# Attention without a drain between head pairs, outputs and row sums by transposes

## What was changed

The loop over pairs has its first and last pass written out, so that a pass can finish the pass before: the last three steps' products and the last group's output are done within the first steps of the next pair, and only the last pair drains. The last pair leaves out the loads, chunks, units and row of a following pair. Outputs and sums are turned by eight transposes into two banks instead of eight fp32 products with a folding matrix and ones; VectorE adds the two halves of the outputs and sums the 128 partial sums of each row by two reductions. The maxima and the identity for their row are fp32r. The conditioning products move from step 12 of a group to step 3, ahead of the product that waits for the output copy. The units move from steps 4, 7, 10 and 13 of a group to 8, 11 and 14.

```diff
-        UNIT_STEP = {u // 4 * NS + 4 + 3 * (u % 4): u for u in range(UNITS)}
-        assert max(UNIT_STEP) < (GH - 1) * NS - AHEAD and S % RING == 0
+        UNIT_STEP = {u // 3 * NS + 8 + 3 * (u % 3): u for u in range(UNITS)}
+        assert UNIT_STEP[(GH - 1) * NS + 8] >= NC and S % RING == 0
...
-        mx, nm = sb("chunk_max", [P, TG, NC]), sb("neg_max", [P, TG])
+        mx, nm = sb("chunk_max", [P, TG, NC]), sb("neg_max", [P, TG], F32R)
+        ident_r = sb("ident_r", [P, P], F32R)
         OTs, rinv = t["kpeT"][:, 0:CH], sb("row_inv", [P, TG])
         sums = t["kpeT"][:, CH:2 * CH]
-        fold = sb("fold_hi_lo", [P, VH])
+        total, halves = sb("row_total", [P, TG]), sb("halves_sum", [P, TG, VH])
...
-        MOD_STEP, MOD_COL = 12, CH - 2
-        SUM_COL = TG * VH
-        assert H * GH == 6 * DK - M0 and MOD_COL >= SUM_COL + 2 * TG
+        MOD_STEP, MOD_COL = LAG, CH - 2
+        totals, halved = sem("a_totals"), sem("a_halves")
+        assert H * GH == 6 * DK - M0 and MOD_STEP < T_STEP
...
+        def behind(j, g):
+
+            return g >= 0 or not is_int(j) or j > 0
+
+        def over_pairs(eng, body):
+
+            body(0)
+            with eng.Fori(1, H // 2 - 1) as j:
+                body(j)
+            body(H // 2 - 1)
+
+        def within(j, steps, per):
+
+            return not is_int(j) or j * per + steps < H // 2 * per
...
-                last = nc.tensor.matmul(kv_ps[0:1, i * P:(i + 1) * P], nm[:, i:i + 1], t["ident"][:],
+                last = nc.tensor.matmul(kv_ps[0:1, i * P:(i + 1) * P], nm[:, i:i + 1], ident_r[:],
...
-            with pe.Fori(0, H // 2) as j:
+            def body(j):
...
-                def out_transposed(g):
-                    pe.wait_ge(o_copied, group_done(j, g))
-                    pe.wait_ge(mod_added, j * G + g + 1)
-                    pe.wait_ge(o_done, group_done(j, g - 1))
-                    pe.wait_ge(sums_copied, group_done(j, g))
-                    for i in range(TG):
-                        qs = slice(i * P, (i + 1) * P)
-                        nc.tensor.matmul(OT_ps[:, i * VH:(i + 1) * VH], OTs[:, qs], fold[:], start=True, stop=True)
-                        last = nc.tensor.matmul(OT_ps[:, SUM_COL + 2 * i:SUM_COL + 2 * i + 2], sums[:, qs], ones[:],
-                                                start=True, stop=True)
-                    last.then_inc(ot_done, 1)
-
...
                     scores(s)
-                    pe_chunk(pe, j, s + A0)
-                    if head_step in UNIT_STEP:
+                    if within(j, s + A0, S):
+                        pe_chunk(pe, j, s + A0)
+                    if head_step in UNIT_STEP and within(j, hl + 1, 2):
+                        if n == 8:
+                            pe.wait_ge(totals, j * G + g)
                         pe_unit(pe, UNIT_STEP[head_step], j * 2 + (hl + 1), kv_ps, 0)
-                    if n == NEG_ROW:
-                        issued = sum(at_step <= head_step for at_step in UNIT_STEP)
+                    if n == NEG_ROW and within(j, g + 1, G):
+                        issued = sum(at_step <= head_step for at_step in UNIT_STEP) if within(j, hl + 1, 2) else 0
                         pe_row(pe, j, g + 1, (j * 2 + (hl + 1)) * UNITS + issued)
                     if n == MOD_STEP:
                         pe.wait_ge(mod_loaded, (j * G + (g + 1)) * 16)
-                        if g == 0:
-                            pe.wait_ge(o_done, group_done(j, -1))
+                        pe.wait_ge(o_done, group_done(j, g - 2) if behind(j, g - 1) else 1)
                         for k in range(DK):
                             last = nc.tensor.matmul(OT_ps[:, MOD_COL:], wm[:, k, :], t["silu_cols"][:, :, k],
                                                     start=(k == 0), stop=(k == DK - 1))
                         last.then_inc(mod_done, 1)
-                    if s >= LAG:
-                        products(s - LAG)
-                    if n == T_STEP and g >= 1:
-                        out_transposed(g - 1)
-                for s in range(S - LAG, S):
-                    products(s)
-                out_transposed(G - 1)
+                    if behind(j, s - LAG):
+                        products(j, s - LAG)
+                    if n == T_STEP and behind(j, g - 1):
+                        pe.wait_ge(mod_added, j * G + g + 1)
+                        out_transposed(j, g - 1)
...
+            def out_transposed(j, g):
+                pe.wait_ge(sums_copied, group_done(j, g))
+                pe.wait_ge(row_copied, group_done(j, g + 1 if within(j, g + 1, G) else g))
+                for i in range(TG):
+                    qs = slice(i * P, (i + 1) * P)
+                    nc.tensor.transpose(kv_ps[:, qs], sums[:, qs], t["ident"][:])
+                pe.wait_ge(o_copied, group_done(j, g))
+                pe.wait_ge(o_done, group_done(j, g - 1))
+                for i in range(TG):
+                    qs = slice(i * P, (i + 1) * P)
+                    last = nc.tensor.transpose(OT_ps[:, qs], OTs[:, qs], t["ident"][:])
+                last.then_inc(ot_done, 1)
+
+            over_pairs(pe, body)
+            for s in range(S - LAG, S):
+                products(H // 2 - 1, s)
+            out_transposed(H // 2 - 1, G - 1)
...
+            def out_scaled(j, g):
+                dve.wait_ge(ot_done, group_done(j, g))
+                nc.vector.reduce_sum(total[:], kv_ps[:].rearrange("p (t k) -> p t k", t=TG), AX.X).then_inc(totals, 1)
+                nc.vector.reduce_sum(halves[:], OT_ps[:].rearrange("p (t b d) -> p t d b", t=TG, b=2), AX.X)\
+                    .then_inc(halved, 1)
+                dve.wait_ge(totals, j * G + g + 1)
+                nc.vector.reciprocal(rinv[:], total[:]).then_inc(inv_done, 1)
+                dve.wait_ge(inv_done, j * G + g + 1)
+                dve.wait_ge(halved, j * G + g + 1)
+                n = CT + (g % GH) * TG
+                dst = t["O"][:, n:n + TG, bass.ds((j * 2 + g // GH) * VH, VH)]
+                nc.vector.tensor_tensor(dst, halves[:], rinv[:].unsqueeze(2).broadcast_to([P, TG, VH]), ALU.mult)\
+                    .then_inc(o_done, 1)
```

More of the change, by code:

```diff
@@ L1051, in unit_parts, with pe_unit @@
                     vv[par][:, tiles, VH:])
-        def pe_unit(pe, u, heads, ps, behind):
+        def pe_unit(pe, u, heads, ps, ahead):
             if u == 0:
                 pe.wait_ge(w_loaded, heads * 16 + 16)
-            pe.wait_ge(unit_split, heads * UNITS + u + 1 - behind)
+            pe.wait_ge(unit_split, heads * UNITS + u + 1 - ahead)
             if u < NC:
@@ L1150, in _ @@
                 load_q(0, g, 0)
-            sync.wait_ge(constants, 9)
+            sync.wait_ge(constants, 8)
             load_mod(0, 0)
@@ L1156, in pair @@
                     sp.wait_ge(unit_done, (j * 2 + (hl + 1)) * UNITS)
-                    load_w(H - 1 if last and hl == 1 else j * 2 + (hl + 1))
+                    if not (last and hl == 1):
+                        load_w(j * 2 + (hl + 1))
                     for g in range(hl * GH + 2, hl * GH + GH + 2):
-                        load_q(j, g, min(2 * j + g // GH, H - 1) if is_int(j) else 2 * j + g // GH)
+                        if within(j, g, G):
+                            load_q(j, g, 2 * j + g // GH)
                         if not (last and g == G + 1):
@@ L1166, in _ @@
             pair(H // 2 - 1, last=True)
-            sp.wait_ge(q_loaded, 16 * (G * H // 2 + 2))
-            sp.wait_ge(w_loaded, 16 * (H + 1))
+            sp.wait_ge(q_loaded, 16 * (G * H // 2))
+            sp.wait_ge(w_loaded, 16 * H)
         @block.tensor
@@ L1177, in _ @@
                 pe_unit(pe, u, 0, first_ps[u % 4], min(u, 3))
-            pe.wait_ge(constants, 9)
+            pe.wait_ge(constants, 8)
             for s in range(A0):
@@ L1241, in _, with products @@
                         last.then_inc(mod_done, 1)
-                    if s >= LAG:
-                        products(s - LAG)
-                    if n == T_STEP and g >= 1:
-                        out_transposed(g - 1)
-                for s in range(S - LAG, S):
-                    products(s)
-                out_transposed(G - 1)
+                    if behind(j, s - LAG):
[3 more added lines that the diff above has]
+                        out_transposed(j, g - 1)
+            def products(j, s):
+                g, n = s // NS, s % NS
+                par = head_buffer(g)
+                pe.wait_ge(p_hi_done, done(j, s, S))
+                if n == 0:
+                    pe.wait_ge(o_copied, group_done(j, g - 1))
+                if g % GH == 0 and n % UV == 0:
+                    pe.wait_ge(unit_split, 1 + (j * 2 + g // GH) * UNITS + NC + n // UV + 1)
+                nc.tensor.matmul(O_ps[:], vv[par][:, n, :], phi[s % RING][:], start=(n == 0), stop=False)
+                pe.wait_ge(p_lo_done, done(j, s, S))
+                nc.tensor.matmul(O_ps[:], vv[par][:, n, :], plo[s % RING][:],
```

(66 more changed lines are left out.)

## The computation

```python
def attend(q_nope, q_pe, k_nope, k_pe, v):
    ...
    def block(args):
        qn_b, qp_b = args
        s = jnp.einsum('bqhd,bkhd->bhqk', qn_b, k_nope) + jnp.einsum('bqhr,bkr->bhqk', qp_b, k_pe)
        p = jax.nn.softmax(s.astype(jnp.float32) * scale, axis=-1).astype(v.dtype)
        return jnp.einsum('bhqk,bkhd->bqhd', p, v)
...
def adaln(cvec, w_mod, b_mod):
    m = jax.nn.silu(cvec) @ w_mod + b_mod
    return [t[:, None, :] for t in jnp.split(m, 6, axis=-1)]
```

## Baseline

| | before |
|---|---|
| time, median of 3 runs | 3034.62 us (3034.16 to 3034.88) |
| profiled execution | 3039.84 us, its span 3038.0 us |
| granted TensorE clock, mean | 0.927 |
| busy, share of the span: TensorE, VectorE, ScalarE, GpSimd | 89%, 60%, 48%, 41% |
| GpSimd, low half of the probabilities (L129) | 640 times, mean 1286 ns |
| VectorE, chunk maximum (L1095) and running sum (L1339) | 690 ns each |
| ScalarE, exponential (L1280) and high half (L1283) | 598 and 621 ns |
| TensorE idle before L1207, for the output copy of L1265 | 17.9 us in 24 waits, longest 0.8 us |
| a key unit (L1059) and a value unit (L1064) in a steady stretch | about 1.0 and 0.8 us from its first record to what follows |
| the conditioning products of a group (L1239), 16 records | 1.84 us; what follows starts 1.7 us after their first |
| transposes of 128x128 fp32 elsewhere (L1652) | 144 instructions, 144 records, mean 281 ns |

### One profiled run, no edit

How to read it: one execution, slowest core, us unless ns; L and a number is a source line. 1 busy time by engine, 2 the same in 40 slices (tenths; PEclk the granted TensorE clock), 3 DMA queues, 4 the chain that set the end, 5 groups by cost and what they waited for, 6 DMA issues and landing times. The chain is left out here.

```text
span 3038.0 us, 48585 instructions
## 1 busy us (share of the span) xinstructions
PE 2704.5 (89%) x14043; PEld 2168.7 (71%) x14043; DVE 1835.3 (60%) x3350; ACT 1472.2 (48%) x2641; POOL 1252.9 (41%) x1157
## 2 busy tenths in 40 slices
PE   6999697999999999999999979980489999999991
PEld 3899555577868786877787868870368888888880
DVE  2444324777767776777677744338846566565643
ACT  2444112477767776777677732221045444454432
POOL 0333300477767776777677723222011212212214
PEclk8999798799989999999999989985589999999995
DMA  6222300000000000000000033322067677676737
GB/s 201 69 66 71 108 1 24 21 20 21 20 22 20 21 20 22 20 21 20 22 20 21 20 119 112 118 99 56 0 193 205 163 193 194 160 211 173 179 103 271
DMA packets 252641, 259.77 MB, mean 86 GB/s; under 512 B 20848, under 2 KB 214496, under 8 KB 252192
## 3 DMA queue, kind: packets, MB, share of 16 engines
q1 hardware_dynamic: 231344, 207.66, 22.3%
q0 software_dynamic: 10752, 38.05, 6.1%
q10 hardware_dynamic: 10352, 11.81, 1.1%
HBM read 201.59 MB, written 56.07 MB: 85 GB/s over the span
## 5 line engine op out<-in xcount | busy, mean ns | idle before, releaser
L129 POOL TENSOR_TENSOR probT_lo<-probT,probT_hi 128x512 fp32r<-128x512 f32 x640 | 819.1, 1286 | 367.3 <-ACT probT_hi L1283 316.7
L1095 DVE TENSOR_REDUCE chunk_max<-A_ps 128x1 f32<-128x512 f32 x664 | 457.2, 690 | 276.5 <-PE A_ps L1087 253.4
L1280 ACT ACTIVATE probT<-S_ps 128x512 f32<-128x512 f32 x640 | 382.6, 598 | 295.2 <-PE S_ps L1195 260.0
L1339 DVE TENSOR_TENSOR sum_ps<-sum_ps,probT 128x512 f32<-128x512 f32 x608 | 419.6, 690 | 0.4
L1283 ACT CAST probT_hi<-probT 128x512 fp32r<-128x512 f32 x640 | 397.1, 621 | 20.4
L2003 POOL DMA_INDIRECT s_acc<-ys,idx x48 | 86.1, 1794 | 519.2 <-DVE ys L2117 519.2
L1207 PE MATMUL O_ps<-probT_hi,v_hi_lo 128*128 128x512 f32 x640 | 271.5, 424 | 20.7 <-ACT kpeT L1265 17.9
L1087 PE MATMUL A_ps<-k_hi,q_hi 96*128 96x512 f32 x664 | 271.9, 413 | 9.8 <-DVE k_lo L129 7.6
L1193 PE MATMUL S_ps<-q_hi,k_hi 97*128 97x512 f32 x640 | 263.0, 411 | 5.9 <-issue 5.3
L1209 PE MATMUL O_ps<-probT_lo,v_hi_lo 128*128 128x512 f32 x640 | 256.5, 401 | 4.0 <-POOL probT_lo L129 3.8
L1194 PE MATMUL S_ps<-q_lo,k_hi 96*128 96x512 f32 x640 | 258.1, 403 | 0.0
(11 more groups left out here) (341 smaller groups left out, 6159.4 us busy)
## 6 DMA issues: line engine op xcount, KB each, us to landing
w_piece<-in_w_e_gate SPq DMA_DIRECT2D x64, 512.0 KB, 6.2
w_piece<-in_w_e_up SPq DMA_DIRECT2D x64, 512.0 KB, 7.4
w_piece<-in_w_e_down SPq DMA_DIRECT2D x64, 512.0 KB, 6.6
kpeT<-in_w_mod SPq DMA_DIRECT2D x32, 512.0 KB, 4.2
s_rows<-row SPq DMA_DIRECT2D x18, 520.0 KB, 2.9
s_acc<-kpeT SPq DMA_DIRECT2D x18, 512.0 KB, 2.6
z<-s_acc SPq DMA_DIRECT2D x18, 512.0 KB, 7.3
wm<-in_w_mod SPq DMA_DIRECT2D x8, 1024.0 KB, 11.8
```

The lines of the kernel that those rows point to most:

```text
L129: return eng.tensor_tensor(lo, src, hi.bitcast(F32), ALU.subtract)
L1095: nc.vector.reduce_max(mx[:, i, c:c + 1], A_ps[s % 2][:], AX.X).then_inc(max_done, 1)
L1280: nc.scalar.activation(prob[s % RING][:], S_ps[s % 2][:], ACT.Exp, scale=SCALE).then_inc(exp_done, 1)
L1339: ins = nc.vector.tensor_tensor(sum_ps[:], sum_ps[:], prob[s % RING][:], ALU.add)
```

## Timing with the edit

New time over old: 0.9631, so faster.

The changed kernel takes 2925.2 us (median of four runs, 2921.0 to 2927.1) against 3034.8 us (four runs, 3034.2 to 3042.6): the ratio is 0.9631, 95% interval 0.9612 to 0.9651.

A forecast was written before the change was run, and what follows sets the result against it. The prediction took TensorE, at 1.39 us a step, to bound the latent tokens' attention, with GpSimd and VectorE just below. Its terms gave 88 us less 8 us for VectorE, 80 us off, so 2955 us, range 2935 to 2985.

The forecast's parts named there:

- The frame: Attention of the latent tokens: TensorE sets the pace at 1.39 us a step; savings count until GpSimd or VectorE binds.
- dropping the last group's score chunks: Last pair: the dropped chunks bring nothing, as GpSimd binds there.
- the price of the row: Maxima row on TensorE: falls from eight passes to four, 0.45 us in each of 32, 14 us.
- The transposes: Outputs and sums on TensorE: 1.70 us becomes 0.96 us for eight single transposes, 0.74 us x 32, 24 us.
- 8 us for VectorE: Taken off the gain: two reductions of 0.69 us a group, in a burst where a step leaves VectorE no slack.
- the forecast's net: Outputs and sums: 24 us from transposes less 8 us for VectorE's reductions, 16 us.
- The wait for the output copy: Within a pair, TensorE's 0.95 us wait for ScalarE's copy in 24 groups, filled by conditioning products, 22 us.
- The boundaries: Drains between pairs: some 6 us saved at each of three, 18 us; 2.5 us of issue at loop's end probably stays.
- The last pair: Last pair no longer prepares a head that doesn't exist: ten units of 0.9 us and a row, 10 us.
- The clock: Half clock after a pair's drain, counted within the some 6 us at each of three boundaries.
- The way to the slower side: After the conditioning products, crowding stalls TensorE over 2 us a group, half clock: about 120 us lost, 3065 us; slower 0.04.
- the 2.2 us forecast: VectorE's two added reductions in a group come in one burst of about 2.2 us; two chunk buffers hide some 1.8.

## Looking back

### Why the gain was larger than forecast

**The main cause of the outcome.** TensorE set the pace in the attention, and the change took work and waits off it; the loop shrank from 1204.0 to 1088.6 us. Taken back one at a time from the changed kernel, the parts were worth 28.9 us of the loop (the maxima row in fp32r), 31.9 us (the conditioning products beside the output copy), 19.2 us (transposes for the outputs and sums, VectorE's reductions counted against them) and 8.6 us (no drain). Together that is 88.6 us; timed, the same four runs gave 33, 27, 24 and 2 us. The work that the last pair no longer does for a pair that doesn't exist is 12 us more. So two parts make half of the gain, the row's type and the place of the conditioning products. The forecast of 80 us fell short most by the row, 14 us of the 30 us that were missed.

**The frame was right, but for one step.** The forecast said that TensorE bounds the loop and that what is taken from it counts in full, until GpSimd (1.29 us a step) or VectorE binds. With TensorE at 1.39 us a step neither did for long; TensorE waited 4.4 us for VectorE's maxima in the whole loop. The forecast also said that dropping the last group's score chunks brings nothing, as GpSimd binds there; that was wrong, as the steps ran at 1.17 us and TensorE waited for GpSimd only 1.5 us at their end.

**The step that failed most: the price of the row.** The forecast counted the row's eight records of 0.12 us, expected four of the same 0.12 us, and came to 14 us. It took the records in the trace for passes of equal price. Measured, one fp32 product of 128 columns took 0.24 us (0.96 us for four), one fp32r product 0.06 us (0.24 us for four): a factor of four, not of two. The gap ahead of the row and the delay behind it fell too, by 0.15 us. That makes 0.87 us a row and 28 us in all. Going back to fp32 alone cost 28.9 us of the loop; the type alone in the kernel before brought 28 us (ratio 0.9908), where 14 us would have been a ratio of 0.995, outside the interval. The Trainium skill says in "FP8 and Floating Point Precision", section "TensorE Precision Notes", that true FP32 takes four passes through the array; the trace shows two records for it and agrees on the time, 0.24 us against 0.06 us.

**The transposes.** The forecast took 0.96 us for eight of them, from the eight records of the row, and a gain of 24 us; they took 0.79 us, and the gain is 0.91 us in each of 32 groups, 29 us. That the forecast came near was luck, as it used the row's records as a price here too, and they are no unit of cost. Against this it set 8 us for VectorE. The product-based output put back alone, without VectorE's reductions, cost 19.2 us of the loop and 24 us as timed (give or take 9), where the forecast's net was 16 us, so how far the net was off is not shown.

**The wait for the output copy.** Forecast: 0.95 us in 24 groups, 22 us, filled by the conditioning products. The mechanism held, the idle time before the product went from 20.7 us to none, and moving the products back alone cost 31.9 us of the loop (27 us timed). The count was short: the trace puts 24 waits down to the copy and 4 more, 2.7 us, to ScalarE's high half, as groups change 28 times inside the four pairs; without drains the copy also has to be covered at the 3 boundaries, so 31 times.

**The boundaries.** Forecast: 6 us at each of three, 18 us, the issue at the loop's end staying. For all parts together that size is about right: read from the traces, the two groups (of 20 steps each) about a boundary took 83.0, 80.9 and 79.3 us before, 26.6 us in all above the 72.2 us of such groups elsewhere, and 66.8, 71.9 and 68.4 us after, 6.7 us above 66.8. That is 20 us. But the drain is not the whole of it: put back alone in the changed kernel it cost 8.6 us of the loop, and 2 us as timed, less than the runs can tell apart. Nor did the issue stay: it was 5.3 us in three waits before and is 2.3 us in one after, as two boundaries cross no turn of the loop (the jump back to its start) any more. Writing the two passes out in the kernel before, with nothing else, was no gain clear of the noise (ratio 0.9985, 0.9970 to 1.0000). A drain with fp32 products in it was the dearer one: the clock fell in or right behind every one of the three drains of the kernel before, for 27 us in all, and every one with the passes written out, for 20 us. With transposes in it, it fell for 10 us in all: not at the first boundary, where the drain lost 2.1 us, and for 3.4 us behind the third, which has no turn either. No run changed what is in a drain and nothing else.

**The last pair.** Forecast 10 us, all for ten units and a row; read 12 us, of which some 4 are the dropped chunks that the forecast put at nothing.

**The clock, which the sum counted only behind the boundaries.** In the profiled executions the loop spent 71 us at half clock before and 31 us after. A product starts every 0.43 us there and every 0.23 us at the full clock, so a microsecond at half clock costs up to 0.46 us, and the 40 us fewer are worth up to 18 us, of which the forecast had some 6 (about 2 at each boundary). The mean clock of the whole kernel is lower in every execution before (0.923 to 0.929) than in any after (0.930 to 0.932), but 0.001 of it is 6 us at half clock, so the 40 us are one reading from a wide spread. For the same reason it can't be said which part brings the clock back: with any one part taken back the half clock took 29 to 38 us of the loop, and with one part alone added to the kernel before 81 or 86 us, and neither set of figures differs by more than executions of one kernel do.

**What stays open.** The four parts (88.6 us) and the last pair (12 us) make 101 of the 115.4 us. Of the other 14, some 11 stand at the boundaries, where all parts together gained 20 us and the drain alone 8.6; that part is argued from the lengths of the groups. No run took back the move of the key and value units to later steps. And as each part's figure is from one execution and the timed ones carry 8 to 10 us each way, a remainder of 14 us is within what the runs leave open.

**The way to the slower side** (transposes, row and reductions crowding together, over 2 us of waiting for VectorE in each group and half clock each time) did not occur: 4.4 us of waiting in all, and less half clock than before.

### What to carry to other kernels

Price a product from start to start in its own type: in this kernel an fp32 product of 128 columns cost four fp32r ones, though the trace shows two records for it. Where one engine sets the pace, look for work of its own without an urgent reader and put it where the engine waits for a copy; here 1.7 us of it covered 0.95 us of waiting at no cost. Before a difference in the granted clock is read as an effect of an edit, look at how far executions of one kernel differ: here the mean clock of the kernel before went from 0.923 to 0.929, and its time from 3052.8 to 3035.0 us.

### What the runs showed of the hardware

VectorE's scaling of the output took 1.44 us at the median after the change, and 0.42 us before. The operands are the same in size, but before one of them lay in PSUM, and after both lie in SBUF. The timelines of VectorE and of GpSimd in the same microseconds:

```profile
910.73 0.68 DVE L1345 TENSOR_REDUCE row_total<-kv_ps 128x4 f32<-128x512 f32 x1
911.33 0.68 DVE L1346 TENSOR_REDUCE halves_sum<-OT_ps 128x256 f32<-128x512 f32 x1
911.92 0.17 DVE L1349 RECIPROCAL row_inv<-row_total 128x4 f32<-128x4 f32 x1
912.24 1.44 DVE L1354 TENSOR_TENSOR f_in_attn_out<-halves_sum,row_inv 128x256 f32 x1
913.60 0.68 DVE L1111 TENSOR_REDUCE chunk_max<-A_ps 128x1 f32<-128x512 f32 x1
```
```profile
910.72 4.10 POOL L129 TENSOR_TENSOR probT_lo<-probT,probT_hi 128x512 fp32r<-128x512 f32 x3 [0.99 <-ACT probT_hi L1307]
```

GpSimd works through the stretch, and the burst is 2.87 us (910.73 to 913.60) instead of the 2.2 us forecast. In the kernel with the drain put back, the same instruction in a drain, where GpSimd is idle, took 0.43 us:

```profile
1105.81 0.43 DVE L1354 TENSOR_TENSOR f_in_attn_out<-halves_sum,row_inv 128x256 f32 x1
```

And in the kernel with the fp32 products back, where one operand lies in PSUM again, it took 0.42 us while GpSimd was at work:

```profile
914.15 0.42 DVE L1349 TENSOR_TENSOR f_in_attn_out<-OT_ps,row_inv 128x256 f32 x1
```
```profile
913.82 4.08 POOL L129 TENSOR_TENSOR probT_lo<-probT,probT_hi 128x512 fp32r<-128x512 f32 x3 [1.91 <-ACT probT_hi L1303]
```

So the longer time needs both, two operands in SBUF and a GpSimd instruction under way. In 30 of the 32 groups of the changed kernel the scaling took 1.39 to 1.52 us and ended 0.28 us behind the GpSimd instruction that was under way at its start, which still had 1.10 to 1.24 us to run; in the last two, with GpSimd just done or idle, it took 0.43 us.

The Trainium skill says in "SBUF — State Buffer", section "SBUF: two separate sides", that a VectorE instruction with two SBUF inputs and a GpSimd instruction that reads SBUF share a pair of ports under an exclusive lock, so that the later one waits; the trace agrees with it, 1.44 us with both operands in SBUF against 0.42 us with one in PSUM, GpSimd at work in both.

TensorE's granted clock fell to the half level in or right behind each of nine drains with waits and fp32 products with narrow outputs (three each in the kernel before, with the row alone in fp32r and with the passes written out; 6.8 or 10.2 us at half clock, the drain 6.1 us long at the first boundary with the passes written out), and two of three drains with transposes (4.3 us long where it did not fall). A turn of the loop left TensorE 1.3 to 3.5 us without work where its queue had been drained (2.5, 1.5 and 1.3 us in the kernel before), and 2.3 us in the changed kernel, without a drain.

How far executions of one kernel lie apart goes with the clock: thirteen executions of the kernel before took 3035.0 us at a mean granted clock of 0.929 to 3052.8 us at 0.923.
